# RWKV-7 chunk state kept without its last decay, and the guard of k's norm inside the product with 1/norm

## The chip, the cores and the metric

The kernel runs on the eight cores of one Trainium2 chip, one batch element per core, with no traffic between cores. A core has five engines that run their own instruction streams and wait for each other by semaphores: PE (matmul), DVE (VectorE), ACT (ScalarE), POOL (GpSimd) and SP (DMA issue). A matmul writes to PSUM; the other engines read it from there, POOL excepted. The time is the device time of the slowest core, in microseconds (us). Less is better.

## The reference

The reference is a two-layer encoder trunk on an input of 8 x 2048 x 1024. The change touches the RWKV-7 time mixing of layer 0, eight heads of 64 channels. Cut to what matters:

```python
def rwkv7_step(S, inp):
    r_t, w_t, k_t, v_t, kk_t, a_t = inp
    sa = jnp.einsum("bhvk,bhk->bhv", S, -kk_t)
    S = (S * w_t[:, :, None, :] + jnp.einsum("bhv,bhk->bhvk", sa, kk_t * a_t)
         + jnp.einsum("bhv,bhk->bhvk", v_t, k_t))
    y = jnp.einsum("bhvk,bhk->bhv", S, r_t)
    return S, y

kk = heads(k * k_k)
kk = kk / jnp.maximum(jnp.sqrt(jnp.sum(kk * kk, axis=-1, keepdims=True)), 1e-12)
```

The state S is 64 x 64 per head and is carried over 2048 steps. Around it stand projections, two low-rank products, the decay `exp(-exp(..))`, a group norm of y, a bonus term and a gate. The rest of the trunk (four SwiGLU feed-forward blocks, an RG-LRU branch, a stick-breaking attention layer, sandwich norms) is the same in both kernels.

## The kernel before

The program is a row of stages with barriers between: feed-forward, the input norm, RG-LRU, the low-rank products (`lora`), RWKV (`*_rwkv`), output projection, two feed-forward blocks, attention, feed-forward. Nothing overlaps across a barrier.

**Units.** The RWKV stage works through 16 units. A unit is a pair of heads (`hp`, 128 channels on the partitions) and 512 tokens (`q`), in 8 chunks of 64 tokens. Unit u has `hp = u % 4` and `q = u // 4`, so the state of a head pair goes from unit u - 4 to unit u.

**The order.** `rwkv_order` writes down one list of steps, and every engine walks through it with its own part of each step. A unit has a front part (`FRONT`: projections `pr`, `pk`, `pv`, the normed key `kk`, `nrm`, `kn`, the sum of log decays `cum`, and `til`), a middle (`MIDDLE`: masked products `mN`, `mQ`, `mL`, `mB`, `mK` and the five doublings `s1` to `x5` of a triangular inverse) and a back (`BACK`: `u0`, `m1`, `gt`, `rm`, the chunk steps `c0` to `c7`, `y`, group norm and output). `LAGS` sets the middle 1.2 and the back 2.35 units behind the front, and the list is sorted by these positions. So between two chunk steps of unit u stand steps of the middle of unit u + 1 and of the front of unit u + 2 or u + 3. An engine takes its instructions strictly in that order.

**The chunk loop.** For chunk c, PE adds `GT` times the state before (in bf16, `PB[c - 1]`, or `Pn` for chunk 0) to the columns of chunk c in PSUM bank 7 (L1419), where `gather` has left the chunk's own contributions. DVE then makes the state after the chunk, (PSUM + old state) times the decay of the chunk, `ECE[:, c]`. It does so with three instructions: `PB` in bf16 for the matmuls (L1629), `Pf` in float32 for the next chunk (L1631), both as PSUM x ECE + `DPf`, and then `DPf`, which is `Pf` times the decay of the next chunk (L1635). The `DPf` of chunk 0 is made in step `rm` (L1621), behind the sum `RT2` (L1617). PE waits for `Pf` of chunk c - 1 before it starts chunk c (L1416), and step `y` waits for `Pf6` (L1426).

**The norm of k.** POOL multiplies k by `k_k` (L1261), ACT squares it (L1482), PE sums the squares over a head (step `nrm`), DVE takes the larger of that and 1e-24 and moves it from PSUM to SBUF (L1579), ACT makes the logarithm and exp(-0.5 x) of it (L1485, L1487), and DVE multiplies k by it (step `kn`, L1583). POOL starts on that result with L1278, followed by L1285, L1288 and L1289. `til` on DVE makes `At` (L1589) and `Bt` (L1592).

**The decays.** DVE's scan L1575 makes the running sum, ACT the exponentials, and POOL copies the last column of each chunk into `ECE` (L1273), of which there are three. POOL's L1266 and L1269 stand before that copy.

In the names of the profile `area` is the shared buffer of the middle and back tiles, `XT` the one from which most tiles of the front are carved, and `ps` is PSUM. L1602 are the masked products, L1611 the updates of the triangular inverse, L1316 the matmul of both kinds, L1348 the projections.

## Time and profile before

| | us |
|---|---|
| median of the runs shown | 4201.46 |
| lowest and highest | 4198.26, 4513.43 |
| the profiled execution, its time | 4202.91 |
| its span, first to last instruction, slowest core | 4201.9 |
| spans of the eight cores | 4177.4 to 4201.9 |
| RWKV stage within it (848 to 1420) | 572 |

The page of the profile gives PE 3269.7 us busy (78% of the span), DVE 1792.6 (43%), ACT 1816.8 (43%) and POOL 484.0 (12%) for the whole. Such a share is a mean over stages with different limits, so it says little about one of them. In the feed-forward stages PE is busy for nearly all the time. In the RWKV stage no engine is, and there the time line of each engine has to be read together with the waits: a row names what ended the idle time before an instruction.
### The profile page before, as it was taken

The page shows a single profiled execution, that of the slowest core. Times are in us where ns is not written, and L with a number is a line of the kernel's source. Part 1 is how long each engine was busy: PE and PEld are TensorE (multiplying, and loading weights), DVE is VectorE, ACT ScalarE, POOL GpSimd, SP SyncE. Part 2 cuts the span into 40 slices and gives each one's busy share as a digit, 9 for nine tenths or more (in the row PEclk, how much of TensorE's full clock was granted, in tenths as well). Part 3 has the DMA queues.
Part 4 walks back from the last instruction along what each step waited for, and adds up shares of the span by engine and source line. Part 5 has one row for each costly group of instructions (what it writes and reads, how often), then busy time and mean ns, then how long its engine had stood idle before and what let it go on. Part 6 is the DMA issues. An engine that isn't in the chain of part 4 may idle for free.

```text
span 4201.9 us, 62273 instructions; the slowest of 8 cores (4177.4 to 4201.9 us)
## 1 busy us (share of the span) xinstructions
PE 3269.7 (78%) x22426; PEld 1519.0 (36%) x22736; DVE 1792.6 (43%) x2889; ACT 1816.8 (43%) x2359; POOL 484.0 (12%) x661
## 2 busy tenths in 40 slices
PE   6999824467776369999999995877786756579997
PEld 2444301135545224444444442432332221134443
DVE  2232235457777241242322223466665655432313
ACT  2322126555554141223231210548789899623221
...
DMA packets 103098, 247.27 MB, mean 59 GB/s; under 512 B 28688, under 2 KB 35088, under 8 KB 100752
## 3 DMA queue, kind: packets, MB, share of 16 engines
...
## 4 chain that ended last, share of the span: by engine, by line
PE 63%; ACT 11%; DVE 11%; issue 9%; DMA 3%; POOL 1%; DVEq 0%; ACTq 0%; SPq 0%; another core or an unknown queue 0%; POOLq 0%
PE ps L229 14%; PE ps L234 14%; PE ps L249 14%; ACT E L935 3%; ACT ATT L953 3%; PE ps L1348 2%; PE ps L849 2%; PE ps L1316 2%; PE ps L174 2%; DVE ACC L1038 2%; PE ps L840 1%; ACT SQ L166 1%; PE ps L857 1%; PE ps L449 1%; PE ps L890 1%
## 5 line engine op out<-in xcount | busy, mean ns | idle before, releaser
L313 DVE TENSOR_TENSOR ACTT<-SG,ps 128x512 bf16<-128x512 f32 x352 | 241.9, 687 | 1156.3 <-PE ps L234 1085.9
L229 PE MATMUL ps<-HT,WIN 128*128 128x512 bf16 x2760 | 663.8, 381 | 12.9 <-DVE HT L300 9.8
L276 ACT ACTIVATE SG<-ps 128x512 f32<-128x512 f32 x352 | 210.0, 597 | 1066.6 <-PE ps L229 1056.2
L234 PE MATMUL ps<-HT,WIN 128*128 128x512 bf16 x2760 | 661.0, 379 | 3.1
L249 PE MATMUL ps<-ACTT,WOUT 128*128 128x512 bf16 x2760 | 607.3, 379 | 2.9
L229 PEld LDWEIGHTS ps<-HT,WIN 128*128 128x128 bf16 x2816 | 276.4, 98 | 346.3 <-issue 17.4
L234 PEld LDWEIGHTS ps<-HT,WIN 128*128 128x128 bf16 x2816 | 275.8, 98 | 333.0 <-issue 1.4
L249 PEld LDWEIGHTS ps<-ACTT,WOUT 128*128 128x128 bf16 x2816 | 275.5, 98 | 332.2
L953 ACT ACTIVATE ATT<-ps 128x1024 bf16<-128x1024 f32 (+2 forms) x320 | 282.4, 883 | 124.2 <-PE ps L890 114.5
L935 ACT ACTIVATE E<-ps 128x1024 f32<-128x1024 f32 (+2 forms) x320 | 284.4, 889 | 84.2 <-PE ps L873 82.9
L1038 DVE TENSOR_TENSOR ACC<-ACC,SP 128x1024 f32<-128x1024 f32 (+2 forms) x224 | 266.6, 1190 | 116.1 <-ACT SP L945 116.0
L945 ACT ACTIVATE SP<-E 128x1024 bf16<-128x1024 f32 (+2 forms) x320 | 297.0, 928 | 43.6 <-ACT E L935 0.9
L881 PE MATMUL ps<-SP,ntri 128*128 128x512 bf16 (+3 forms) x620 | 177.5, 367 | 175.5 <-ACT SP L945 174.1
L201 POOL DMA_DIRECT2D WIN<-l_ffn_w_in x176 | 93.3, 534 | 1256.4 <-PE ps L234 1089.6
L174 PE MATMUL ps<-SQ,ones_m 128*128 128x512 bf16 x314 | 105.2, 492 | 149.9 <-ACT SQ L166 149.7
L1316 PE MATMUL ps<-area 64*64 64x64 bf16 x4864 | 157.5, 219 | 72.8 <-DVE area L1602 51.2
L890 PE MATMUL ps<-ACCB,nones 128*128 128x512 bf16 (+2 forms) x502 | 149.8, 380 | 71.2 <-DVE ACCB L1044 70.4
L1044 DVE CAST ACCB<-ACC 128x1024 bf16<-128x1024 f32 (+2 forms) x256 | 164.9, 644 | 45.4 <-DVE ACC L1038 29.2
L284 ACT ACTIVATE YT<-ps 128x512 f32<-128x512 f32 x128 | 76.4, 597 | 240.8 <-PE ps L249 233.8
L321 DVE TENSOR_TENSOR YT<-YT,ps 128x512 f32<-128x512 f32 x128 | 88.1, 688 | 216.4 <-PE ps L249 209.3
L1316 PEld LDWEIGHTS ps<-area 64*64 64x64 bf16 x4864 | 133.2, 132 | 85.9 <-issue 83.4
L209 POOL DMA_DIRECT2D WOUT<-l_ffn_w_out x128 | 67.8, 535 | 646.3 <-PE ps L249 626.7
...
## 6 DMA issues: line engine op xcount, KB each, us to landing
...
WOUT<-l_ffn_w_out POOLq DMA_DIRECT2D x128, 352.0 KB, 5.3
...
```

The source lines that it names most:

```text
L174: mm = k.nc.tensor.matmul(k.PS[6 + n % 2][:, :], lhsT=k.ones_m[:, :], rhs=k.SQ[n % 2][:, kc, :], start=(kc == 0), stop=(kc == 7))
L229: m = mm(k.PS[i % 2][:, :], lhsT=win[:, kc, 0:128], rhs=ht[:, kc, cols], start=(kc == 0), stop=(kc == 7))
L234: m = mm(k.PS[2 + i % 2][:, :], lhsT=win[:, kc, 128:256], rhs=ht[:, kc, cols], start=(kc == 0), stop=(kc == 7))
L249: m = mm(k.PS[4 + q % 2][:, :], lhsT=wout[:, jj, :], rhs=k.ACTT[:, jj, cols], start=(jj == 0), stop=(jj == 10))
L276: nc.scalar.activation(out=k.SG[i % 2][:, :], in_=k.PS[i % 2][:, :], func=AF.Silu).then_inc(*k.s("silu").inc(i))
L313: nc.vector.tensor_tensor(out=k.ACTT[:, jj, sb * 512:(sb + 1) * 512], in0=k.SG[i % 2][:, :], in1=k.PS[2 + i % 2][:, :], op=ALU.mult).then_ ...
L890: m = mm(k.P8[:, z + h, c1:512], lhsT=k.nones[:, :], rhs=later[:, h, c1:512], start=False, stop=True, skip_group_check=True)
L935: f(out=k.E[i % 2][:, :, c0:512], in_=k.P8[:, 2 * (i % 3):2 * (i % 3) + 2, c0:512], func=AF.Exp).then_inc(*k.s("e").inc(i))
L945: f(out=k.SP[i % 4][:, :, c0:512], in_=k.E[i % 2][:, :, c0:512], func=AF.Ln, bias=1.0).then_inc(*k.s("ln").inc(i))
L953: f(out=k.ATT[i % 3][:, :, c0:512], in_=k.P8[:, 2 * (i % 3):2 * (i % 3) + 2, c0:512], func=AF.Exp).then_inc(*k.s("att").inc(i))
L1038: v.tensor_tensor(out=k.ACC[:, :, c1:512], in0=k.ACC[:, :, c1:512], in1=sp[:, :, c1:512], op=ALU.add).then_inc(*k.s("acc").inc(i))
L1316: m = mm(out[hs, CH[c]], lhsT=lhs[hs, CH[c]], rhs=rhs[hs, CH[c]], start=True, stop=True)
```

## The change

The float32 state is kept without its last decay, in `ST`. A chunk then takes two instructions on DVE. The update is ST = ST x (decay of the chunk before) + PSUM, and the scaling is PB = ST x (decay of this chunk), in bf16, which waits for the update. `Pf`, `DPf` and the extra scaling in step `rm` are gone. PE waits for `Pb` instead of `Pf`. For chunk 0 the decay is the last one of unit u - 4, so `ECE` is kept for seven units instead of three, or the constant 1 in the first four units.

In the norm, ACT takes the logarithm straight from PSUM, with a tiny bias, and DVE's maximum is dropped. The guard becomes a minimum of 1/norm with 1e12, inside the instruction that multiplies k by 1/norm. The PSUM bank of the norm is given free by ACT's logarithm instead of DVE's maximum.

```diff
@@ fills_of @@
     if st == "nrm":
-        return [("f", "NRM", ("rv", (u, "max")))]
+        return [("f", "NRM", ("ra", (u, "nln")))]
@@ pool_rwkv, step kh @@
             pool.wait_ge(*rg((u, "KH1")))
+            pool.wait_ge(*rv((u, "k")))
             tt(out=F["KH"], in0=F["KH"], in1=F["k"], op=ALU.mult).then_inc(*rg.inc((u, "KH")))
             pool.wait_ge(*ra((u, "EC")))
-            if u >= 3:
-                pool.wait_ge(*rv((u - 3, "Pf7")))
-            nc.gpsimd.tensor_copy(out=k.ECE[u % 3][:, :], in_=k.ECX[:, :, 64]).then_inc(*rg.inc((u, "ECE")))
+            if u >= 4:
+                pool.wait_ge(*rv((u - 3, "S0")))
+            nc.gpsimd.tensor_copy(out=k.ECE[u % 7][:, :], in_=k.ECX[:, :, 64]).then_inc(*rg.inc((u, "ECE")))
@@ pe_rwkv, steps gt, c and y @@
-                pe.wait_ge(*rv((u - 1, "Pf7")))
+                pe.wait_ge(*rv((u - 1, "S7")))
...
-                pe.wait_ge(*rv((u, f"Pf{c - 1}") if c else (u - 4, "Pf7")))
+                pe.wait_ge(*rv((u, f"Pb{c}") if c else (u - 4, "Pb8")))
...
-            pe.wait_ge(*rv((u, "Pf6")))
+            pe.wait_ge(*rv((u, "Pb7")))
@@ act_rwkv, step nrm @@
-            act.wait_ge(*rv((u, "max")))
-            f(out=F["RN"], in_=F["RN"], func=AF.Ln, scale=2.0 ** 30).then_inc(*ra.inc((u, "nln")))
+            act.wait_ge(*rp((u, "NRM")))
+            if u > 0:
+                act.wait_ge(*rv((u - 1, "KKN")))
+            f(out=F["RN"], in_=bank("NRM"), func=AF.Ln, scale=2.0 ** 38, bias=k.tiny[:, 0:1]).then_inc(*ra.inc((u, "nln")))
             act.wait_ge(*ra((u, "nln")))
-            f(out=F["RN"], in_=F["RN"], func=AF.Exp, scale=-0.5, bias=k.half30[:, 0:1]).then_inc(*ra.inc((u, "RN")))
+            f(out=F["RN"], in_=F["RN"], func=AF.Exp, scale=-0.5, bias=k.half38[:, 0:1]).then_inc(*ra.inc((u, "RN")))
@@ dve_rwkv @@
-        elif st == "nrm":
-            dve.wait_ge(*rp((u, "NRM")))
-            v.tensor_scalar(out=F["RN"], in0=bank("NRM"), scalar1=1e-24, scalar2=None,
-                            op0=ALU.max).then_inc(*rv.inc((u, "max")))
         elif st == "kn":
             dve.wait_ge(*ra((u, "RN")))
-            v.tensor_tensor(out=F["KKN"], in0=F["KKN"], in1=F["RN"], op=ALU.mult).then_inc(*rv.inc((u, "KKN")))
+            v.scalar_tensor_tensor(out=F["KKN"], in0=F["RN"], scalar=1e12, in1=F["KKN"], op0=ALU.min,
+                                   op1=ALU.mult).then_inc(*rv.inc((u, "KKN")))
...
             v.tensor_tensor(out=Z["RT2"], in0=X["Rt"], in1=bank("RM"), op=ALU.add).then_inc(*rv.inc((u, "RT2")))
-            dve.wait_ge(*rg((u, "ECE")))
-            if u >= 4:
-                dve.wait_ge(*rv((u - 4, "Pf7")))
-            v.tensor_scalar(out=k.DPf[:, :], in0=k.Pf[hp][:, :], scalar1=k.ECE[u % 3][:, 0:1], scalar2=None,
-                            op0=ALU.mult).then_inc(*rv.inc((u, "DP0")))
         elif st[0] == "c" and st[1:].isdigit():
             c = int(st[1])
-            new = k.PS[H_BANK][:, CH[c]]
-            ece = k.ECE[u % 3][:, c:c + 1]
+            ece = k.ECE[u % 7][:, c:c + 1]
+            before = k.ECE[u % 7][:, c - 1:c] if c else k.ECE[(u - 4) % 7][:, 7:8] if u >= 4 else k.one_f[:, 0:1]
             dve.wait_ge(*rp((u, st)))
-            dve.wait_ge(*rv((u, f"DP{c}")))
-            v.scalar_tensor_tensor(out=k.PB[:, c, :] if c < 7 else k.Pn[hp][(q + 1) % 2][:, :], in0=new, scalar=ece,
-                                   in1=k.DPf[:, :], op0=ALU.mult, op1=ALU.add).then_inc(*rv.inc((u, f"Pb{c + 1}")))
-            v.scalar_tensor_tensor(out=k.Pf[hp][:, :], in0=new, scalar=ece, in1=k.DPf[:, :], op0=ALU.mult,
-                                   op1=ALU.add).then_inc(*rv.inc((u, f"Pf{c}")))
-            if c < 7:
-                dve.wait_ge(*rv((u, f"Pf{c}")))
-                v.tensor_scalar(out=k.DPf[:, :], in0=k.Pf[hp][:, :], scalar1=k.ECE[u % 3][:, c + 1:c + 2], scalar2=None,
-                                op0=ALU.mult).then_inc(*rv.inc((u, f"DP{c + 1}")))
+            if c == 0:
+                dve.wait_ge(*rg((u, "ECE")))
+            if c > 0 or u >= 4:
+                dve.wait_ge(*rv((u, f"Pb{c}") if c else (u - 4, "Pb8")))
+            v.scalar_tensor_tensor(out=k.ST[hp][:, :], in0=k.ST[hp][:, :], scalar=before, in1=k.PS[H_BANK][:, CH[c]],
+                                   op0=ALU.mult, op1=ALU.add).then_inc(*rv.inc((u, f"S{c}")))
+            dve.wait_ge(*rv((u, f"S{c}")))
+            v.tensor_scalar(out=k.PB[:, c, :] if c < 7 else k.Pn[hp][(q + 1) % 2][:, :], in0=k.ST[hp][:, :], scalar1=ece,
+                            scalar2=None, op0=ALU.mult).then_inc(*rv.inc((u, f"Pb{c + 1}")))
```

The step order of `rwkv_order` is the same. What changes in DVE's queue is shown at two places of one unit. The first is chunks 0 and 1 with what stands around them, before:

```order
L1611 TENSOR_TENSOR area<-area,ps 128x512 [waits s_rp,s_rg]
L1629 SCALAR_TENSOR_TENSOR PB<-ps,ECE,DPf 128x64 [waits s_rp,s_rv]
L1631 SCALAR_TENSOR_TENSOR Pf<-ps,ECE,DPf 128x64
L1635 TENSOR_SCALAR DPf<-Pf,ECE 128x64 [waits s_rv]
L1579 TENSOR_SCALAR XT<-ps 128x512 [waits s_rp]
L1629 SCALAR_TENSOR_TENSOR PB<-ps,ECE,DPf 128x64 [waits s_rp,s_rv]
L1631 SCALAR_TENSOR_TENSOR Pf<-ps,ECE,DPf 128x64
L1635 TENSOR_SCALAR DPf<-Pf,ECE 128x64 [waits s_rv]
L1602 TENSOR_TENSOR area<-ps,mask 128x512 [waits s_rp]
```

The same place with the change (line numbers are those of the changed kernel; s_rp is PE's semaphore, s_rv DVE's own, s_rg POOL's):

```order
L1612 TENSOR_TENSOR area<-area,ps 128x512 [waits s_rp,s_rg]
L1629 SCALAR_TENSOR_TENSOR ST<-ST,ECE,ps 128x64 [waits s_rp]
L1632 TENSOR_SCALAR PB<-ST,ECE 128x64 [waits s_rv]
L1629 SCALAR_TENSOR_TENSOR ST<-ST,ECE,ps 128x64 [waits s_rp,s_rv]
L1632 TENSOR_SCALAR PB<-ST,ECE 128x64 [waits s_rv]
L1603 TENSOR_TENSOR area<-ps,mask 128x512 [waits s_rp]
```

Chunks 0 and 1 now follow each other with nothing between, since the maximum stood there. The second place is chunks 4 and 5, before:

```order
L1635 TENSOR_SCALAR DPf<-Pf,ECE 128x64 [waits s_rv]
L1602 TENSOR_TENSOR area<-ps,mask 128x512 [waits s_rp]
L1583 TENSOR_TENSOR XT<-XT 128x512 [waits s_ra]
L1611 TENSOR_TENSOR area<-area,ps 128x512 [waits s_rp]
L1629 SCALAR_TENSOR_TENSOR PB<-ps,ECE,DPf 128x64 [waits s_rp,s_rv]
```

and with the change:

```order
L1632 TENSOR_SCALAR PB<-ST,ECE 128x64 [waits s_rv]
L1603 TENSOR_TENSOR area<-ps,mask 128x512 [waits s_rp]
L1583 SCALAR_TENSOR_TENSOR XT<-XT 128x512 [waits s_ra]
L1612 TENSOR_TENSOR area<-area,ps 128x512 [waits s_rp]
L1629 SCALAR_TENSOR_TENSOR ST<-ST,ECE,ps 128x64 [waits s_rp,s_rv]
```

The three wide instructions between the chunks are the same; the product with 1/norm (L1583) has another form, and the last scaling before them is now the one that PE waits for.

## Rows read from the trace of the kernel before

**Rows 1.** Page of the profile: the profiled execution and its slowest core

```profile
span 4201.9 us, 62273 instructions; the slowest of 8 cores (4177.4 to 4201.9 us)
```

**Rows 2.** Table by stretches: the RWKV stage (start:end, length, busy us, clock)

```profile
848.00:1420.00 572.00, 393.36 (x9151) 273.94 (x9200) 389.07 (x864) 290.97 (x503) 184.97 (x160) 0.69 0.01 2
```

**Rows 3.** Waits in the RWKV stage: us in total, times, longest

```profile
PE ps L1419 <- DVE Pf L1631: 66.2, 95, 1.8
...
DVE PB L1629 <- PE ps L1419: 4.9, 22, 0.2
...
DVE XT L1583 <- ACT XT L1487: 3.4, 1, 3.4
```

**Rows 4.** DVE's time line, one unit: start, length, line, operation, out<-in [idle before]

```profile
1177.80 0.69 DVE L1617 TENSOR_TENSOR area<-XT,ps 128x512 bf16<-128x512 bf16 x1 [2.21 <-PE ps L1316]
1178.40 0.85 DVE L1621 TENSOR_SCALAR DPf<-Pf,ECE 128x64 f32<-128x64 f32 x1
1179.18 1.21 DVE L1575 TENSOR_TENSOR_SCAN XT<-mask,XT 128x512 f32<-128x512 bf16 x1
...
1180.89 0.27 DVE L1629 SCALAR_TENSOR_TENSOR PB<-ps,ECE,DPf 128x64 bf16<-128x64 f32 x1
1181.08 0.27 DVE L1631 SCALAR_TENSOR_TENSOR Pf<-ps,ECE,DPf 128x64 f32<-128x64 f32 x1
1181.46 0.26 DVE L1635 TENSOR_SCALAR DPf<-Pf,ECE 128x64 f32<-128x64 f32 x1
1181.63 0.69 DVE L1579 TENSOR_SCALAR XT<-ps 128x512 f32<-128x512 f32 x1
1182.23 0.28 DVE L1629 SCALAR_TENSOR_TENSOR PB<-ps,ECE,DPf 128x64 bf16<-128x64 f32 x1
...
1184.92 0.28 DVE L1629 SCALAR_TENSOR_TENSOR PB<-ps,ECE,DPf 128x64 bf16<-128x64 f32 x1
...
1185.97 0.28 DVE L1629 SCALAR_TENSOR_TENSOR PB<-ps,ECE,DPf 128x64 bf16<-128x64 f32 x1 [0.22 <-PE ps L1419]
...
1187.32 0.68 DVE L1583 TENSOR_TENSOR XT<-XT 128x512 f32<-128x512 f32 x1
...
1188.52 0.28 DVE L1629 SCALAR_TENSOR_TENSOR PB<-ps,ECE,DPf 128x64 bf16<-128x64 f32 x1
...
1189.57 0.28 DVE L1629 SCALAR_TENSOR_TENSOR PB<-ps,ECE,DPf 128x64 bf16<-128x64 f32 x1
...
1190.15 0.54 DVE L1635 TENSOR_SCALAR DPf<-Pf,ECE 128x64 f32<-128x64 f32 x1
1190.61 1.72 DVE L1589 TENSOR_TENSOR XT<-XT,ECX 128x512 bf16<-128x512 f32 x1
...
1194.52 0.27 DVE L1629 SCALAR_TENSOR_TENSOR Pn<-ps,ECE,DPf 128x64 bf16<-128x64 f32 x1
```

**Rows 5.** PE's time line in the same unit

```profile
1185.54 0.26 PE L1419 MATMUL ps<-PB,area 64*64 64x64 bf16 x2 [0.15 <-DVE Pf L1631]
...
1194.75 0.75 PE L1316 MATMUL ps<-area 64*64 64x64 bf16 x16 [1.92 <-DVE area L1602]
```

**Rows 6.** Groups of DVE instructions in the stage: busy us, mean ns

```profile
L1651 DVE SCALAR_TENSOR_TENSOR XT<-XT,LNG 128x512 f32<-128x512 f32 x16 | 11.9, 744 | 8.7 <-POOL XT L1299 8.7
```

**Rows 7.** Line 1621, the scaling ahead of a unit: ns min/median/max

```profile
L1621 DVE TENSOR_SCALAR DPf<-Pf,ECE x16: 248/852/858, 909.1 to 1401.8; 128x64 f32<-128x64 f32 x16
```

**Rows 8.** POOL's time line in the same unit

```profile
1177.94 1.27 POOL L1269 TENSOR_TENSOR XT<-XT 128x512 f32<-128x512 f32 x1
...
1188.15 1.26 POOL L1278 TENSOR_TENSOR XT<-XT 128x512 f32<-128x512 f32 x1 [6.72 <-ACT area L1509]
1189.38 1.27 POOL L1285 TENSOR_TENSOR XT<-XT 128x512 bf16<-128x512 f32 x1
```

**Rows 9.** Time lines at 881 us: a scan on DVE

```profile
882.37 1.51 DVE L1575 TENSOR_TENSOR_SCAN XT<-mask,XT 128x512 f32<-128x512 bf16 x1
```

**Rows 10.** POOL's time line at the same place

```profile
881.54 1.26 POOL L1269 TENSOR_TENSOR XT<-XT 128x512 f32<-128x512 f32 x1
```

More of the change, by code:

```diff
@@ L1160, in dve_lora @@
     for hp in range(4):
-        v.memset(k.Pf[hp][:, :], 0.0)
+        v.memset(k.ST[hp][:, :], 0.0)
         v.memset(k.Pn[hp][0][:, :], 0.0)
@@ L1248, in pool_rwkv @@
     pool, nc, rg = k.pool, k.nc, k.s("rg")
-    tt, ts = nc.gpsimd.tensor_tensor, nc.gpsimd.tensor_scalar
+    tt = nc.gpsimd.tensor_tensor
     ra, rv, rp = k.s("ra"), k.s("rv"), k.s("rp")
@@ L1254, in pool_rwkv @@
         X = k.X[u % 3]
-        col = lambda n: k.PH[:, hp, n:n + 1]
         if st == "kk":
@@ L1260, in pool_rwkv @@
                 pool.wait_ge(*rg((u - 1, "BA")))
-            ts(out=F["KKN"], in0=F["k"], scalar1=col(5), scalar2=None, op0=ALU.mult).then_inc(*rg.inc((u, "KKN")))
+            nc.gpsimd.tensor_scalar(out=F["KKN"], in0=F["k"], scalar1=k.PH[:, hp, 5:6], scalar2=None,
+                                    op0=ALU.mult).then_inc(*rg.inc((u, "KKN")))
         elif st == "kh":
@@ L1617, in dve_rwkv @@
             v.tensor_tensor(out=Z["RT2"], in0=X["Rt"], in1=bank("RM"), op=ALU.add).then_inc(*rv.inc((u, "RT2")))
[L1618 to L1622 removed]
         elif st[0] == "c" and st[1:].isdigit():
             c = int(st[1])
[L1625 to L1626 removed]
+            ece = k.ECE[u % 7][:, c:c + 1]
+            before = k.ECE[u % 7][:, c - 1:c] if c else k.ECE[(u - 4) % 7][:, 7:8] if u >= 4 else k.one_f[:, 0:1]
             dve.wait_ge(*rp((u, st)))
[L1628 to L1636 removed]
+            if c == 0:
[7 more added lines that the diff above has]
+                            scalar2=None, op0=ALU.mult).then_inc(*rv.inc((u, f"Pb{c + 1}")))
+        elif st == "bn":
+            dve.wait_ge(*rp((u, "BN")))
+            v.tensor_tensor(out=Z["BN"], in0=X["VT"], in1=bank("BN"), op=ALU.mult).then_inc(*rv.inc((u, "bn")))
         elif st == "mean":
@@ L1644, in dve_rwkv @@
             v.tensor_tensor(out=Z["d"], in0=bank("Y"), in1=Z["mean"], op=ALU.subtract).then_inc(*rv.inc((u, "d")))
-        elif st == "bn":
-            dve.wait_ge(*rp((u, "BN")))
-            v.tensor_tensor(out=Z["BN"], in0=X["VT"], in1=bank("BN"), op=ALU.mult).then_inc(*rv.inc((u, "bn")))
         elif st == "out":
@@ L1689, in home_rwkv @@
     k.ECX = t("ECX", [128, 8, 65])
-    k.ECE = [t("ECE", [128, 8]) for _ in range(3)]
+    k.ECE = [t("ECE", [128, 8]) for _ in range(7)]
     k.CL = t("CL", [128, 12])
-    k.Pf = [t("Pf", [128, 64]) for _ in range(4)]
+    k.ST = [t("ST", [128, 64]) for _ in range(4)]
     k.Pn = [[t("Pn", [128, 64], BF16) for _ in range(2)] for _ in range(4)]
-    k.DPf = t("DPf", [128, 64])
     k.PB = t("PB", [128, 7, 64], BF16)
@@ L1801, in home @@
     k.gneps = t("gneps", [128, 1])
-    k.half30 = t("half30", [128, 1])
+    k.half38 = t("half38", [128, 1])
+    k.tiny = t("tiny", [128, 1])
     k.P8 = k.es.enter_context(nc.psum_tensor("ps", [128, 8, 512], F32))
@@ L1977, in dve_program @@
     v.memset(k.gneps[:, :], GN_EPS)
-    v.memset(k.half30[:, :], 15.0 * math.log(2.0))
+    v.memset(k.half38[:, :], 19.0 * math.log(2.0))
+    v.memset(k.tiny[:, :], 2.0 ** -63)
     v.memset(k.ones_bf[:, :], 1.0).then_inc(*k.s("ones").inc(0))
```

4 lines of the change are left out of this document (2 added, 2 removed).

## The prediction

> **What bounds the kernel now.** I read the kernel stage by stage, since the change touches one stage only. The page gives the span, 4201.9 us [rows 1]; the run that was profiled took 4202.9 us, and the median of the runs shown is 4201.5 us, so a difference worked out on the span can be taken from the median. The table by stretches gives the stage: 572 us for 16 units, with DVE busy for 389 us and PE for 393 us [rows 2]. Neither is full, so the stage is a chain that passes from engine to engine, and the waits tell where. PE waits 66.2 us, in 95 places, for DVE's `Pf` of the chunk loop, while DVE waits for the chunk matmul only 4.9 us, in 22 places [rows 3]. The time line of DVE in one unit [rows 4] shows why. From `RT2` at 1177.80 to `At` and `Bt` at 1190.61 its instructions stand end to end: DVE is the chain there. The rest of the unit, from one `RT2` back to the projections, is a chain over PE, ACT and POOL, which ends at `RT2` with 2.21 us of idle DVE, and which the change does not touch. What matters is when PE gets the mask product behind `At` and `Bt` (its wait of 1.92 us for L1602 in [rows 5]), since the projections of the next unit stand behind it in PE's queue.
>
> **The hand-over of a chunk.** With nothing between two chunks, one turn takes 1.05 us: `PB` at 1184.92, `PB` again at 1185.97 [rows 4]. It is made of the second update 0.20 us later (as 1180.89 to 1181.08), its 0.28 us to 1185.39, the matmul at 1185.54 (0.15 us later), and 0.43 us from there to DVE's next instruction [rows 4, 5]. After the change the second instruction depends on the first. The trace has that distance: `Pf` at 1181.08, the dependent `DPf` at 1181.46, 0.38 us instead of 0.20. A scaling of 128x64 takes 0.26 us where nothing disturbs it. No row shows one that writes bf16; `PB` (bf16) takes 0.27 us and `Pf` (f32) 0.27 us, so the type costs nothing there, and I take 0.25. The other bound is 0.85 us, what the scaling in line 1621 takes in the median [rows 7]. The new turn is 0.38 + 0.25 + 0.15 + 0.43 = 1.21 us; I use 1.20.
>
> **DVE's own time for a chunk.** Before: 0.20 for `PB`, 0.38 for `Pf` up to the dependent `DPf`, 0.17 for that one, together 0.75 us of its queue (1180.89 to 1181.63). After: 0.38 + 0.17 = 0.55 us. A chunk costs the larger of 1.20 us and 0.55 us plus the work placed behind it.
>
> **Step by step through the unit of [rows 4]**, start to start:
> - `DPf` before the scan goes. It held DVE from 1178.40 to 1179.18, but only because POOL's L1269 ran until 1179.21 [rows 8]. The scan then starts inside that POOL operation. A scan that did so at 882.37 took 1.51 us and ended 1.08 us after POOL's operation of 881.54 (which ended at 882.80), instead of the 1.21 us of a free one [rows 4, 9, 10]. So it would end at 1179.21 + 1.08 = 1180.29 instead of 1180.39: -0.10, not -0.78. A stall moves from a small instruction to the next one. Minimum and median of that line, 0.25 and 0.85 us [rows 7], tell the two kinds of unit apart: I count 10 units of the held kind and 6 of the free one, where the removal saves 0.16.
> - Chunk 0 to 1: 1.34 before, with the `max` of the norm (0.60 of the queue) between. That goes, and the turn decides: 1.20, -0.14.
> - Chunks 1 to 3: 2.69 before (1182.23 to 1184.92), with one 512-wide instruction of 0.60 behind each. After, 0.55 + 0.60 = 1.15, less than a turn: 2.40, -0.29.
> - Chunk 3 to 4: nothing between, 1.05 before, 1.20 after: +0.15.
> - Chunk 4 to 5: 2.55 before with three 512-wide instructions behind it. The chunk gives 0.20 back; the product with 1/norm, 0.68 us at 1187.32, becomes a form with three operands, and the like of it in line 1651 takes 0.744 [rows 6]: +0.06. Together -0.14.
> - So chunk 5 starts 0.52 us early, at 1188.00. Its scaling, at 1188.38, falls into POOL's L1278, which also starts earlier, at about 1187.6, and ends at 1188.87. It is held: `DPf` at 1190.15 took 0.54 us and ended as POOL's L1285 did (1189.38 + 1.27 = 1190.65) [rows 8], although the next POOL operation followed directly. So it ends at 1188.92 and chunk 6 starts at 1189.50, 0.07 earlier than 1189.57. Its scaling is held again until 1190.14.
> - `At` starts at 1190.06 instead of 1190.61: **-0.55 us** for the unit. `Bt` and the mask product follow unchanged, and PE gets it 0.55 us sooner.
> - Chunk 7 (1194.52): 0.55 instead of 0.39, since it had two updates and no scaling behind them. +0.16, behind the mask product. Only the `x5` update and the mean wait for it, beside the projections on PE: counted at nothing. If that cover is gone, it costs 0.16 a unit, 2.6 us in all.
>
> ACT takes the logarithm of the norm straight from PSUM, a DVE instruction sooner. DVE waits for 1/norm in one place only, for 3.4 us, in the first unit [rows 3]; elsewhere it is there in time, and what ACT gains or loses is worth nothing. In the first unit the `max` lay on that path: -0.7 us. The queue of ECE buffers (7 instead of 3) and the later release of the norm's PSUM bank (by ACT instead of DVE) touch no wait of [rows 3]: nothing. POOL has the same instructions.
>
> **Sum.** 14 of the 16 units have a front part of a later unit in them: 10 at -0.55 and 4 at about -0.60, -7.9 us. The first front, -0.7. The 15th unit has fewer instructions between its chunks: -0.3. The last has none: 7 turns at +0.15, less the 0.25 us scaling, +0.8. Together -8.1 us. 4202.9 becomes 4194.8 and the median 4201.5 becomes **4193 us**.
>
> **A rule against a row.** A wait on an instruction of the same engine costs 0.18 us here: 0.38 from `Pf` to the waiting `DPf` against 0.20 from `PB` to `Pf` without one [rows 4]. The Trainium skill (VectorE: DVE Perf Modes, The DRAIN you can't avoid) says that a semaphore between chained Vector operations costs nothing extra. I go by the row; what the rule would give is the first rival.
>
> **The rivals.**
> 1. *The dependent scaling starts like a free one*, 0.20 us after the update. Then a chunk takes 0.37 us of DVE and a turn 1.02 us. The five distances from chunk 0 to 5 are 1.02, 1.02, 1.02, 1.05 and 2.37 us instead of 1.20, 1.20, 1.20, 1.20 and 2.41: another -0.7, some -1.3 us a unit and -18 us in all, 4183 us. The rows speak against it, since every `DPf` after a `Pf` stands 0.38 us off. Chance 0.1.
> 2. *The time is given back in the next stretch.* `At` comes earlier, but PE, ACT and POOL start the next unit no sooner: the projections, the table loads or POOL's four operations set the pitch. Then the unit stays as it is, 4200 to 4203 us. For it speaks that DVE sits idle for a third of a unit; against it, that PE waits 1.92 us for the mask product [rows 5], more than 0.55. Chance 0.22.
> 3. *Slower: POOL does not let the scaling in.* Place: chunks 5 and 6, where POOL runs four operations in a row from L1278. The scaling is now what PE waits for; before, it stood beside the matmul. If it were held through two POOL operations, to 1190.1 in chunk 5, chunk 6 would start at 1190.7, its scaling would end after 1192, and `At` would start some 1.5 us late: 14 x 1.5 = +21, 4222 us. It decides from the point at which the two together are held for more than 0.6 us longer than I have it. Against it is the row at 1190.15, which got in between two POOL operations. Chance 0.08. The Trainium skill (VectorE: DVE Perf Modes, What auto-detection actually checks) has one-source instructions between SBUF tiles use both ports whatever the type; by that the bf16 scaling is held as the f32 one is.
> 4. *All of DVE's saving counts.* Some 8 x 0.20 + 0.60 + 0.16 = 2.4 us a unit, -38 us, 4163 us. It needs the turn of 1.20 us to be hidden everywhere; chunk 3 to 4 has nothing to hide it. Chance 0.05.
>
> **How the numbers follow.** My forecast (4187 to 4199 us) has 0.55. With rival 1 and rival 2 that makes 0.87; the range from 4181 to 4204 us holds these, and leaves out rivals 3 and 4. It also takes the 0.16 us of chunk 7, and 2 us of scatter between runs. A difference of under 2%, 84 us, cannot be told from none, and no case reaches that: faster 0.01, same 0.98, slower 0.01.
>
> **What would show it.** In the changed profile: update to scaling 0.38 us apart; 1.20 us between chunks 0, 1, 2, 3, 4; PE's wait for the loop still near 66 us or above; scans of 1.8 us or more in 10 units; scalings of 0.5 us in chunks 5 and 6; the stage some 8 us shorter. The forecast is wrong if `At` is not earlier against `RT2`, or if it is and the next `RT2` isn't.

## The result, and the profile after

The changed kernel took 4194.1 us in the median of 20 runs, with 4185.6 the lowest. Against runs of the kernel before on the same chip its ratio is 0.9972 (95% interval 0.9962 to 0.9981), which on 4201.5 us is 11.8 us less (8 to 16). The ratio leaves out executions in which one half of the chip ran at a lower clock; medians of all runs hold them and can't be compared. The forecast was 8.1 us less.

The page after, its table by stretches for the RWKV stage (start:end, length, then busy us of PE, PEld, DVE, ACT and POOL, and PE's granted clock) and its waits there (us in total, times, longest), slowest core:

```profile
span 4187.6 us, 62424 instructions; the slowest of 8 cores (4174.2 to 4187.6 us)
```

```profile
848.00:1420.00 572.00, 399.85 (x9200) 268.10 (x9200) 358.77 (x721) 290.08 (x505) 189.42 (x168) 0.71 0.02 6
```

```profile
PE ps L1419 <- DVE PB L1632: 65.1, 84, 1.9
...
PE ps L1317 <- DVE area L1603: 30.9, 28, 2.5
DVE ST L1629 <- PE ps L1419: 29.5, 51, 0.6
...
DVE XT L1583 <- ACT XT L1490: 4.0, 1, 4.0
```

Against [rows 1 to 3]: DVE is busy for 30 us less, and PE waits for the chunk loop as long as before (65.1 for 66.2). Now DVE waits for the chunk matmul too, 29.5 us where it was 4.9: what DVE saves beyond the turn of a chunk comes back as that wait. The place of L1583's one wait is the first unit still, and it is longer.

DVE's time line of one unit (start, length, line, operation, out<-in, idle before), to set beside [rows 4]:

```profile
1171.81 0.69 DVE L1618 TENSOR_TENSOR area<-XT,ps 128x512 bf16<-128x512 bf16 x1 [2.21 <-PE ps L1317]
1172.42 1.88 DVE L1578 TENSOR_TENSOR_SCAN XT<-mask,XT 128x512 f32<-128x512 bf16 x1
1174.22 0.66 DVE L1612 TENSOR_TENSOR area<-area,ps 128x512 bf16<-128x512 bf16 x1
1174.80 0.27 DVE L1629 SCALAR_TENSOR_TENSOR ST<-ST,ECE,ps 128x64 f32<-128x64 f32 x1
1175.18 0.26 DVE L1632 TENSOR_SCALAR PB<-ST,ECE 128x64 bf16<-128x64 f32 x1
1175.97 0.28 DVE L1629 SCALAR_TENSOR_TENSOR ST<-ST,ECE,ps 128x64 f32<-128x64 f32 x1 [0.54 <-PE ps L1419]
...
1177.16 0.28 DVE L1629 SCALAR_TENSOR_TENSOR ST<-ST,ECE,ps 128x64 f32<-128x64 f32 x1
...
1178.73 0.28 DVE L1629 SCALAR_TENSOR_TENSOR ST<-ST,ECE,ps 128x64 f32<-128x64 f32 x1 [0.34 <-PE ps L1317]
...
1179.96 0.28 DVE L1629 SCALAR_TENSOR_TENSOR ST<-ST,ECE,ps 128x64 f32<-128x64 f32 x1 [0.59 <-PE ps L1419]
...
1181.12 0.68 DVE L1583 SCALAR_TENSOR_TENSOR XT<-XT 128x512 f32<-128x512 f32 x1
...
1182.32 0.28 DVE L1629 SCALAR_TENSOR_TENSOR ST<-ST,ECE,ps 128x64 f32<-128x64 f32 x1
1182.70 0.56 DVE L1632 TENSOR_SCALAR PB<-ST,ECE 128x64 bf16<-128x64 f32 x1
1183.85 0.28 DVE L1629 SCALAR_TENSOR_TENSOR ST<-ST,ECE,ps 128x64 f32<-128x64 f32 x1 [0.58 <-PE ps L1419]
1184.24 0.26 DVE L1632 TENSOR_SCALAR PB<-ST,ECE 128x64 bf16<-128x64 f32 x1
1184.41 1.71 DVE L1590 TENSOR_TENSOR XT<-XT,ECX 128x512 bf16<-128x512 f32 x1
```

POOL's time line beside it:

```profile
1171.96 1.26 POOL L1270 TENSOR_TENSOR XT<-XT 128x512 f32<-128x512 f32 x1
...
1181.95 1.26 POOL L1279 TENSOR_TENSOR XT<-XT 128x512 f32<-128x512 f32 x1 [6.60 <-DVE XT L1583]
```

What the reader is to see: update to scaling 0.38 us (1174.80 to 1175.18), a turn of 1.17 us (1174.80 to 1175.97), 1.19 in the next one and 1.23 in the fourth (1178.73 to 1179.96), the first and the fourth with DVE idle before the update, the second with a 512-wide instruction in it that just fits; the scan at 1.88 us, begun inside POOL's L1270; the scaling of chunk 5 at 0.56 us, which ends near the end of POOL's L1279 (1183.21); and `At` 12.60 us behind `RT2` instead of 12.81 in [rows 4]. In this unit chunk 2 to 3 took 1.57 us: DVE sat idle for 0.34 us before the update at 1178.73, although PE began the chunk matmul in its normal place, at 1177.94, 0.40 us behind the start of the scaling. It is the same unit as in [rows 4], and it gained 0.21 us; most units of the changed kernel have 11.6 to 12.3 us.

**One table for all kernels.** The stage from its first DVE instruction on a projection to the start of the last output tile's instruction, as the mean of the eight cores of each profiled execution, is split by starts and ends of instructions in the time lines. The head up to the first `RT2` is 49.2 to 49.7 us in every kernel and has no column. The next three columns hold 13 units: `RT2` to the first projection matmul of the unit, from there to the end of the last one, and from that to the next `RT2`. Kernels are named by the labels of the experiments below.

| us | RT2 to At, per unit | RT2 to projections | first to last projection | to next RT2 | last two units | tail | stage |
|---|---|---|---|---|---|---|---|
| before | 12.65 | 242.0 | 124.3 | 69.1 | 56.0 | 18.3 | 558.9 |
| after | 12.15 | 236.6 | 121.0 | 68.3 | 55.9 | 18.9 | 550.0 |
| after_again | 12.12 | 236.5 | 121.2 | 69.3 | 55.8 | 18.9 | 551.0 |
| norm_only | 12.38 | 238.6 | 123.4 | 69.1 | 55.7 | 18.1 | 554.4 |
| chunk_only | 12.12 | 237.0 | 122.0 | 67.3 | 55.9 | 19.2 | 551.0 |
| with_dp0 | 12.53 | 241.8 | 120.7 | 68.3 | 56.2 | 19.4 | 555.9 |
| free_scale | 11.15 | 224.3 | 122.9 | 69.1 | 52.5 | 17.5 | 535.5 |
| pool_later | 11.83 | 234.4 | 121.3 | 69.0 | 56.0 | 18.9 | 549.0 |
| mean3_before | 12.65 | 244.0 | 115.5 | 69.0 | 55.2 | 19.1 | 552.0 |
| mean3_after | 12.17 | 243.3 | 106.8 | 69.9 | 55.5 | 19.7 | 544.6 |
| fill2_after | 12.15 | 240.0 | 110.2 | 69.4 | 55.1 | 19.2 | 543.6 |
| after_best | 11.85 | 237.0 | 111.2 | 68.6 | 55.1 | 19.3 | 540.4 |
| after_best_again | 11.85 | 237.2 | 111.5 | 68.6 | 55.1 | 19.3 | 541.0 |
| fill_loop | 11.69 | 233.6 | 112.2 | 73.0 | 54.6 | 19.3 | 542.3 |

So the stage is 8.9 us shorter: 5.4 come before the projections, where the forecast had all of it, and 3.3 while the projections run, where it had nothing. The span, as a mean of the eight cores, fell from 4191.4 to 4182.1 us, by 9.3; so hardly anything moved outside the stage.

### The profile page after: what moved, and what is told of

It reads as the page before. It is cut to its first block, busy times and chain, and to the rows that moved or that the text cites. A ratio compares the mean times of both kernels' runs of the same rounds, so it can differ in the third digit from the quotient of the medians.

```text
span 4187.6 us, 62424 instructions; the slowest of 8 cores (4174.2 to 4187.6 us)
## 1 busy us (share of the span) xinstructions
PE 3293.4 (79%) x22736; PEld 1510.5 (36%) x22736; DVE 1761.6 (42%) x2746; ACT 1814.5 (43%) x2359; POOL 484.2 (12%) x661
## 4 chain that ended last, share of the span: by engine, by line
PE 62%; ACT 12%; DVE 11%; issue 9%; DMA 3%; POOL 1%; DVEq 0%; ACTq 0%; SPq 0%; POOLq 0%
PE ps L229 14%; PE ps L234 14%; PE ps L249 14%; ACT E L935 3%; ACT ATT L953 3%; PE ps L849 2%; PE ps L174 2%; PE ps L1349 2%; PE ps L1317 2%; DVE ACC L1038 2%; ACT SQ L166 1%; PE ps L840 1%; PE ps L857 1%; PE ps L449 1%; PE ps L890 1%
## 5 line engine op out<-in xcount | busy, mean ns | idle before, releaser
L313 DVE TENSOR_TENSOR ACTT<-SG,ps 128x512 bf16<-128x512 f32 x352 | 242.0, 687 | 1159.1 <-PE ps L234 1096.0
L1038 DVE TENSOR_TENSOR ACC<-ACC,SP 128x1024 f32<-128x1024 f32 (+2 forms) x224 | 266.6, 1190 | 115.5 <-ACT SP L945 115.5
L890 PE MATMUL ps<-ACCB,nones 128*128 128x512 bf16 (+2 forms) x512 | 153.0, 383 | 67.3 <-DVE ACCB L1044 67.1
L1317 PE MATMUL ps<-area 64*64 64x64 bf16 x4864 | 152.9, 217 | 52.5 <-DVE area L1603 30.9
```

The costliest lines, as they stand in the source:

```text
L313: nc.vector.tensor_tensor(out=k.ACTT[:, jj, sb * 512:(sb + 1) * 512], in0=k.SG[i % 2][:, :], in1=k.PS[2 + i % 2][:, :], op=ALU.mult).then_ ...
L890: m = mm(k.P8[:, z + h, c1:512], lhsT=k.nones[:, :], rhs=later[:, h, c1:512], start=False, stop=True, skip_group_check=True)
L1038: v.tensor_tensor(out=k.ACC[:, :, c1:512], in0=k.ACC[:, :, c1:512], in1=sp[:, :, c1:512], op=ALU.add).then_inc(*k.s("acc").inc(i))
L1317: m = mm(out[hs, CH[c]], lhsT=lhs[hs, CH[c]], rhs=rhs[hs, CH[c]], start=True, stop=True)
```

## The experiments

The theory after the first look: the unit is shorter by the handed-over chunk loop as forecast, and the rest comes from TensorE's clock in the projections. The rivals: the norm's part does it; the scaling's dependence costs nothing; the second part is scatter.

**Each part by itself.** `norm_only` is the kernel before with the norm's edits, `chunk_only` the changed kernel without them, `after_again` the changed kernel once more.

```diff
 norm_only, against before (cut)
-            v.tensor_scalar(out=F["RN"], in0=bank("NRM"), scalar1=1e-24, scalar2=None, ...
...
-            v.tensor_tensor(out=F["KKN"], in0=F["KKN"], in1=F["RN"], op=ALU.mult)
+            v.scalar_tensor_tensor(out=F["KKN"], in0=F["RN"], scalar=1e12, in1=F["KKN"], op0=ALU.min, op1=ALU.mult)
...
+            f(out=F["RN"], in_=bank("NRM"), func=AF.Ln, scale=2.0 ** 38, bias=k.tiny[:, 0:1])
```

> The norm's edits alone, on the chunk loop of before. Theory A (DVE's queue and the turn decide, as in the forecast): with the maximum gone chunk 0 to 1 falls from 1.34 us to the old turn of 1.05 us and nothing else moves, so RT2 to At shortens by 0.29 us in a unit, 12.65 to about 12.36 us in the mean, and the stage by about 4 us, ratio to before about 0.999. The first unit's head (first k update to first RT2) stays at 49.3 us, since the maximum was not on its path. Theory B (the maximum lay on the path to 1/norm): the head would shorten by 0.7 us and At come earlier by that too. Theory C (the number of projection blocks that run at the full TensorE clock follows from how soon the block comes): the share of full-clock blocks, 1.1 of 13 a core before and 3.5 of 13 after, rises somewhat, to about 2, and each is worth some 1.8 us; if the share is chance, it can come out anywhere between 1 and 4.

> The chunk loop's edits alone, the maximum stays on DVE. Theory A: a chunk takes 0.55 us of DVE, and with the maximum behind it 1.15 us, still less than a turn of 1.20 us, so the maximum costs nothing and RT2 to At is that of the full change: 12.15 us in the mean, within 0.05. The two parts do not add: 0.29 + 0.50 would be 0.79, but the full change gives 0.50. If instead the parts add, RT2 to At is 12.4 us. Time against before: ratio 0.997 to 0.999, depending on how many projection blocks get the full clock.

> The changed kernel once more, as the measure for the others on the same chip. RT2 to At 12.15 us, stage 550 us (mean over cores), ratio to before 0.997. If the share of projection blocks at the full clock (3.5 of 13 a core) belongs to the kernel and not to the execution, it comes out between 3 and 4 again; if it is chance, it may be 1 or 5.

Ratios: norm_only 1.0027 (0.9943 to 1.0111), chunk_only 0.9963 (0.9917 to 1.0009), after_again 0.9964 (0.9925 to 1.0002). The first says nothing by its time: the interval is 17 parts in a thousand wide. Its stage can be read: `At` comes 0.27 us sooner a unit. The chunk part alone brings `At` to 12.12, all of the change's 0.50. So the parts don't add: in the changed loop the turn decides between chunks 0 and 1, and a `max` placed there lies beside it. The stage of chunk_only, 551.0, is that of after_again.

Some of the scatter between the rows of the table has nothing to do with either part. PE's time line in the kernel before, another core, shows it:

```profile
1146.44 0.38 PE L1316 MATMUL ps<-area 64*64 64x64 bf16 x13
1148.05 0.68 PE L1316 MATMUL ps<-area 64*64 64x64 bf16 x19 [1.23 <-issue]
```

PE waits for nothing that the profile shows in the midst of a product. Such gaps sum to 4.3 us a core before, 4.8 after, 5.3 in after_again and 3.1 in chunk_only. Many stand at the same place of the program in most cores of a kernel, and an edit moves them. A difference of 1 or 2 us between two stages in this table is not told from them.

**The clock of the projections.** PE's time line before the first projections of one unit, in two cores of the kernel before. Here is core 5:

```profile
992.09 0.59 PE L1438 MATMUL ps<-area,BLKM 128*128 128x512 bf16 x1 [0.41 <-ACT area L1530]
993.75 0.44 PE L1316 MATMUL ps<-area 64*64 64x64 bf16 x16 [1.08 <-DVE area L1602]
994.12 1.90 PE L1348 MATMUL ps<-HT,WH 128*128 128x512 bf16 x8
```

and here core 6, at the same place:

```profile
995.93 0.63 PE L1316 MATMUL ps<-area 64*64 64x64 bf16 x16 [2.06 <-DVE area L1602]
996.49 3.60 PE L1348 MATMUL ps<-HT,WH 128*128 128x512 bf16 x8
```

In both cores L1316 starts 16.3 us behind `RT2`. The eight matmuls take 1.90 us in one and 3.60 us in the other, the two levels of the clock, 2.4 and 1.2 GHz; and the core with the fast ones had the mean's matmul within the wait. (The record of it may be missing in core 6.) The pair is a hint and no more: over the 104 such blocks of the kernel before, a matmul of the first block takes 0.41 us on average both where the mean's matmul has a record just ahead of it and where it has none. Hence the test: two more matmuls of the mean, whose results nobody reads, in the wait of PE.

```diff
 mean3_after, against after; mean3_before has it against before
             bank = to_bank(u, "MEAN")
+            for _ in range(2):
+                mm(bank[:, :], lhsT=k.BLKM[:, :], rhs=k.Z["Yb"], start=True, stop=True)
             mm(bank[:, :], lhsT=k.BLKM[:, :], rhs=k.Z["Yb"], start=True, stop=True).then_inc(*rp.inc((u, "MEAN")))
```

> The changed kernel, with the matmul of the mean (128x512) issued three times instead of once, in a place where PE waits 0.3 to 0.5 us for DVE's mask product just before the projections. Theory C (the clock follows PE's activity before the block): with PE busy through that wait, more projection blocks run at the full clock, up to 10 of 13 a core; each is worth 1.8 us, less 13 x 0.6 us for matmuls that no longer fit into the wait, so the stage ends 3 to 8 us shorter than that of the changed kernel. Rival: the clock comes back at its own time whatever stands in that gap; then the share stays at 3.5 of 13 and the extra 1.2 us of matmul, less the wait of 0.3 to 0.5 us, cost 0.7 us a unit, some +9 us.

> The kernel before, with the matmul of the mean issued three times, as in the run on the changed kernel. Theory C holds for either chunk loop: projection time from 92.6 us to about 78 us a core, and since PE waits 1 us for DVE's mask product there, most of the extra 1.2 us is hidden: stage 559 to about 546 us, ratio to before 0.997. Rival (only the denser chunk loop of the changed kernel lets the clock come back): projection time stays above 88 us. If both kernels then have a clean clock, their stages differ by the loop alone, 5 to 6 us (mean3_after took 544.6 us).

mean3_after: 0.9954 (0.9915 to 0.9992). First to last projection falls from 121.0 to 106.8 us over the 13 units, while the stretch before it grows by 6.7, as the mask product now stands behind the extra matmuls. PE's time line of core 0 in the same unit as above:

```profile
1000.41 0.63 PE L1439 MATMUL ps<-area,BLKM 128*128 128x512 bf16 x1 [0.79 <-ACT area L1514]
1000.84 0.63 PE L1440 MATMUL ps<-area,BLKM 128*128 128x512 bf16 x1
1001.40 0.63 PE L1317 MATMUL ps<-area 64*64 64x64 bf16 x16
1001.96 1.96 PE L1349 MATMUL ps<-HT,WH 128*128 128x512 bf16 x8
```

In the kernel before the same edit gives 8.8 us there (124.3 to 115.5), less than in the changed one, with a stage 6.9 us shorter (558.9 to 552.0, where 546 was expected), and 1.0001 (0.9957 to 1.0045) in time, an interval too wide to show it. So the clock in which the projections run depends on how PE was occupied ahead of them, and this is worth up to 14 us in this column (121.0 to 106.8), of which 5 to 7 arrive in the stage. PE's granted clock in these 13 stretches, as a mean of the cores, says the same: 0.82 before, 0.91 in mean3_before, 0.86 after, 0.97 in mean3_after, while PE sits idle in them for 0.8 to 2.0 us in all. Without the new chunk loop and without filling that column reads 124.3 and 123.4; with it 121.0, 121.2, 122.0, 120.7, 122.9 and 121.3. The granted clock there is 0.82 and 0.83 without the loop and 0.86, 0.86, 0.84, 0.85, 0.83 and 0.85 with it. So the gain there goes with the chunk loop and is one of the clock, but its size, 1 to 3 us, is less firm than its sign: the kernel before has one profile only. norm_only (0.829) and free_scale (0.832) hardly differ. What in the new loop raises the clock was not separated.

**Filling without delaying.** The filling moves ahead of PE's wait for the mean's input:

```diff
 fill2_after, against after
-            pe.wait_ge(*ra((u, "Yb")))
             bank = to_bank(u, "MEAN")
+            mm(bank[:, :], lhsT=k.BLKM[:, :], rhs=k.SGL[:, 0:512], start=True, stop=True)
+            pe.wait_ge(*ra((u, "Yb")))
+            mm(bank[:, :], lhsT=k.BLKM[:, :], rhs=k.Z["Yb"], start=True, stop=True)
```

> The changed kernel with two matmuls of 128x512 added around the mean: one on constant data before PE waits for ACT's Y in bf16 (a wait of 0.41 us), one ahead of the mean itself. In the run with the mean issued three times, 7 of 13 first projection blocks a core were clean at the full clock, projection time fell from 89 to 77 us a core, but RT2 to the projections grew by 0.5 us a unit. Theory C (what PE does in the 2 us before the block decides its clock): the same two extra matmuls, one of them now inside the 0.41 us wait, give the same projection time, 77 us, with 0.2 to 0.4 us a unit less of delay: stage 540 to 543 us. Rival (the delay itself gives the clock the time to come back): the projection time rises towards 82 us as the delay shrinks, and the stage stays at 544 to 546 us.

0.9959 (0.9942 to 0.9977). It costs 3.4 us before the projections instead of 6.7 and gives 10.8 within them: stage 543.6.

**Is the scaling's dependence the price?** The scaling reads the state of another head pair, so it has nothing to wait for:

```diff
 free_scale, against after
-            dve.wait_ge(*rv((u, f"S{c}")))
-            v.tensor_scalar(out=..., in0=k.ST[hp][:, :], scalar1=ece,
+            v.tensor_scalar(out=..., in0=k.ST[(hp + 2) % 4][:, :], scalar1=ece,
```

> The changed kernel, with the scaling of a chunk reading the state of another head pair, so that it waits for nothing (its values are not those of the reference). It tells what the dependence costs. Theory A: the scaling starts 0.20 us after the update instead of 0.38 us, a turn is 1.02 us instead of 1.20 us, RT2 to At falls from 12.15 to about 11.4 us, and the last unit's tail from 18.9 to 17.7 us. Rival (the wait on an instruction of the same engine costs nothing, as the skill's page has it): the distance stays at 0.38 us and nothing changes.

0.9937 (0.9922 to 0.9953), stage 535.5: 15 us less than the changed kernel for one dependence of 0.18 us. (The run takes out the wait and the dependence on the data together; it doesn't tell them apart.) DVE's time line shows the distance:

```profile
1164.85 0.27 DVE L1629 SCALAR_TENSOR_TENSOR ST<-ST,ECE,ps 128x64 f32<-128x64 f32 x1
1165.04 0.24 DVE L1631 TENSOR_SCALAR PB<-ST,ECE 128x64 bf16<-128x64 f32 x1
1165.86 0.28 DVE L1629 SCALAR_TENSOR_TENSOR ST<-ST,ECE,ps 128x64 f32<-128x64 f32 x1 [0.58 <-PE ps L1419]
```

The scaling stands 0.19 us behind the update and a turn takes 1.01 to 1.03 us. `At` comes 1.0 us sooner a unit than in the changed kernel and 1.5 sooner than before; the first rival had 1.3. That rival's mechanism is real in size; its condition, that a waiting instruction starts like a free one, does not hold. The Trainium skill (VectorE: DVE Perf Modes, The DRAIN you can't avoid) has the semaphore between chained instructions cost nothing extra; these rows and the 15 us disagree.

**POOL in the chunk loop.** L1279 waits until the scaling of chunk 6 in the back unit beside it is through:

```diff
 pool_later, against after
         elif st == "kn":
             pool.wait_ge(*rv((u, "KKN")))
+            if u >= 2:
+                pool.wait_ge(*rv((u - 2, "Pb7")))
```

> The changed kernel, with POOL's first operation behind the product with 1/norm waiting for the scaling of chunk 6, so that the scalings of chunks 5 and 6 stand beside an idle POOL. Theory A: the scaling of chunk 5 takes 0.25 us instead of 0.56 us, chunk 6 starts 1.20 us after chunk 5 instead of 1.53 us, so At starts some 0.3 us sooner. Bt waits for POOL's result, now 1.3 us after At's start at the earliest, but At itself no longer runs beside four operations in a row: I expect Bt to end 0 to 0.8 us later and the stage to be between -2 and +8 us. Rival (the scaling is long for another reason than POOL): it stays at 0.56 us.

0.9968 (0.9955 to 0.9980). The scaling of chunk 5 and the turn behind it, DVE's time line (lines are two further down here):

```profile
1184.07 0.27 DVE L1631 SCALAR_TENSOR_TENSOR ST<-ST,ECE,ps 128x64 f32<-128x64 f32 x1
1184.44 0.25 DVE L1634 TENSOR_SCALAR PB<-ST,ECE 128x64 bf16<-128x64 f32 x1
1185.28 0.28 DVE L1631 SCALAR_TENSOR_TENSOR ST<-ST,ECE,ps 128x64 f32<-128x64 f32 x1 [0.58 <-PE ps L1421]
```

Away from POOL it takes 0.25 instead of 0.56 us and the turn 1.21 instead of 1.53 (1182.32 to 1183.85 above). `At` comes 0.32 us sooner. Half of that arrives at the projections, 2.2 us for 13 units, as `Bt` now waits for POOL.

The other way round, an extra scaling ahead of the scan, as in step `rm` before, whose result is unused:

```diff
 with_dp0, against after
             v.tensor_tensor(out=Z["RT2"], in0=X["Rt"], in1=bank("RM"), op=ALU.add).then_inc(*rv.inc((u, "RT2")))
+            v.tensor_scalar(out=k.DPf[:, :], in0=k.ST[hp][:, :], scalar1=k.ECE[u % 7][:, 0:1], scalar2=None, ...
```

> The changed kernel with a scaling of 128x64 ahead of the scan again (its result is used by nobody). Theory A (a stall passes from the small instruction to the next): in the units where POOL's operation is under way it takes 0.85 us and the scan 1.21 us instead of 1.88 us, and RT2 to At grows by 0.10 us only; in the others it costs 0.16 us. Stage +1.5 us against the changed kernel. Rival (the removal was worth its whole 0.78 us): RT2 to At grows by 0.5 us in the mean, stage +7 us.

0.9972 (0.9931 to 1.0014). In the unit above it holds DVE for 0.85 us and the scan returns to 1.21: update `X` starts 2.51 us behind `RT2` instead of 2.41, the 0.10 of the forecast. But `At` came 0.38 us later in the mean and the stage is 5.9 us longer, where 1.5 was expected and the rival had 7. The excess lies in units 1, 5, 9 and 13, where `At` came 13.0 to 13.6 us behind `RT2`; the other ten units of the 14 have 12.15 us in the mean against 12.10 in the changed kernel. DVE's time line in one of the four:

```profile
1221.89 0.28 DVE L1631 SCALAR_TENSOR_TENSOR ST<-ST,ECE,ps 128x64 f32<-128x64 f32 x1 [0.58 <-PE ps L1419]
1222.63 1.04 DVE L1634 TENSOR_SCALAR PB<-ST,ECE 128x64 bf16<-128x64 f32 x1 [0.46 <-DVE ST L1631]
```

and POOL's:

```profile
1221.22 1.26 POOL L1286 TENSOR_TENSOR XT<-XT 128x512 bf16<-128x512 f32 x1
1222.44 1.18 POOL L1289 TENSOR_TENSOR XT<-XT,ECX 128x512 bf16<-128x512 f32 x1
```

At 0.38 us behind the update the scaling would have started at 1222.27, 0.17 us ahead of L1289. It started at 1222.63, 0.36 us late, and lasted until L1289 was over (1223.67 against 1223.62). The effect is that of the third rival, met in another kernel, but the lateness is not POOL's. In most of the other ten units the scaling of chunk 6 had the same 0.16 us ahead of the same operation, started on time and took 0.25 or 0.26 us, as it did in the changed kernel at 1184.24. And a dependent scaling starts 0.36 us late elsewhere too, with POOL idle. In the kernel before, DVE's time line:

```profile
1283.74 0.27 DVE L1631 SCALAR_TENSOR_TENSOR Pf<-ps,ECE,DPf 128x64 f32<-128x64 f32 x1
1284.47 0.25 DVE L1635 TENSOR_SCALAR DPf<-Pf,ECE 128x64 f32<-128x64 f32 x1 [0.46 <-DVE Pf L1631]
```

and in the changed kernel:

```profile
1221.19 0.25 DVE L1632 TENSOR_SCALAR Pn<-ST,ECE 128x64 bf16<-128x64 f32 x1 [0.46 <-DVE ST L1629]
```

These places are the same in all eight cores of a kernel and other ones in another kernel. The long chunk 2 to 3 of the unit shown above, 1.57 us for 1.23, has the same size, and may be the same thing: it stands in the same unit of all cores and again in after_again and pool_later. The changed kernel has four such delays between its chunks ahead of `At` (units 0, 4, 8 and 12, 0.2 to 0.35 us each), the kernel before two. So the 1.04 us are a lateness of 0.36 us, whose cause stays open, that put the scaling inside one operation of POOL, and POOL held it until its end.

**Filling and the later POOL together**, once and again, and with more filling inside the chunk loop:

```diff
 after_best: pool_later and fill2_after together; fill_loop adds, in PE's chunk step
+            if c in (1, 2, 6, 7):
+                bank = to_bank(u, "Y")
+                for _ in range(2 if c == 6 else 1):
+                    mm(bank[:, :], lhsT=k.BLKM[:, :], rhs=k.SGL[:, 0:512], start=True, stop=True)
```

> The changed kernel with two edits together: the two filling matmuls around the mean, and POOL waiting for the scaling of chunk 6. Alone they gave stages of 543.6 and 549.0 us against 550.5 (mean of two runs of the changed kernel). The filling acts on the clock of the projections, the wait on DVE's chunk loop, so they should add: stage 541 to 542 us, ratio to before 0.994 to 0.996. If both act through the clock, or if POOL's later operations delay what the filled block waits for, it stays at 543 to 545 us.

> after_best with five more 128x512 matmuls on constant data a unit, one ahead of PE's wait in chunks 1, 2 and 7 and two in chunk 6, where PE waits 0.5 to 1.4 us for the scaling. Theory C: with PE busy through the loop too, the clock is high before the projections in nearly all units: projection time 77 us or less, and the products of the loop run at the full clock: stage 536 to 540 us. Rival: the extra matmuls (0.4 us each at the low clock) come out longer than some waits and delay the turn, by up to 0.1 us in four chunks, and the clock of the projections is no better than in after_best: stage 542 to 547 us.

> The same kernel as the combined one before (the changed kernel, POOL's L1281 waits for the scaling of chunk 6, two filling matmuls around the mean), run again on its own. If its gain over the changed kernel comes from its edits, the stage stays at 540 to 542 us in the mean of the cores, against 550 to 551 of the changed kernel's two profiles, with the projections busy for 78 to 81 us in the 13 blocks, and the ratio to the kernel before is 0.994 to 0.996. If the gain was where that one execution happened to fall, the stage is 546 us or more and the ratio near 0.997.

after_best: 0.9953 (0.9936 to 0.9970) and again 0.9958 (0.9942 to 0.9973), stage 540.4 and 541.0 against 550.0 and 551.0. Their stage, 18 us under the kernel before, repeats within 0.6 us. By the ratios it is 18 to 20 us under the kernel before and 6 to 8 under the changed one, though the intervals still touch the changed kernel's; against the second measurement of the changed kernel, after_again, it is 3 to 5. The stage's 10 us are the firmer number. This is the version to keep. fill_loop gives 0.9952 (0.9931 to 0.9973) and a stage of 542.3, and so wins nothing over it: the projections come 3.4 us sooner, but the stretch behind them grows by 4.4 us. PE's time line in one unit shows what grew:

```profile
1165.39 0.32 PE L1319 MATMUL ps<-area 64*64 64x64 bf16 x8
1167.58 0.68 PE L1319 MATMUL ps<-area 64*64 64x64 bf16 x24 [1.88 <-issue]
```

It is a gap of the kind shown above, in the midst of a product and with the granted clock at 1.00. Such gaps stand at three places behind the projections, the same in all eight cores, and sum to 5.2 us there, against 1.4 in after_best. So the clock is not what took the gain back. What makes the gaps, and whether the added matmuls do, stays open.

Left open: the old loop with PE waiting for `PB` instead of `Pf` was not tried. PE would then write bank 7 while DVE's second update reads it. The new loop reads PSUM once and so lets PE start behind the bf16 result; whether the old one could have done so is not shown.

## Why the prediction was right or wrong

- **Hand-over of a chunk**, 0.38 us to the scaling and 1.20 a turn: right, 0.38 and 1.17 to 1.23.
- **The scan inside POOL's operation**, 1.89 us long and 0.10 gained: right, 1.88, and with_dp0 shows the 0.10 in the unit worked through. Scans of 1.8 us or more stood in 7 to 9 of the 16 units of a core; the forecast had 10.
- **Chunk 5's scaling held until POOL is through**, 0.54: right, 0.56. Chunk 6's I had held too; it took 0.26, with no effect on `At`, which starts 0.56 us after the update either way. What the forecast did not have is chunk 2 to 3 at 1.57 us: by that the unit on which it was worked out gained 0.21 us and not 0.55.
- **The product with 1/norm**, +0.06 from line 1651's 0.744 us: wrong. Line 1583 took 0.681 us as before. The source rows (min/median/max ns) say so:

```profile
L1583 DVE SCALAR_TENSOR_TENSOR XT<-XT x16: 681/681/691, 871.1 to 1343.7; 128x512 f32<-128x512 f32 x16
```

- **-0.55 us a unit**, 14 units, -7.9: the term was mis-sized. To `At` it is 0.50 in the mean of the 14 units (0.13 up to chunk 0, 0.18 from there to chunk 4 where the forecast had 0.28, 0.20 from 4 to 5 where it had 0.14, nothing behind that); at the projections 5.4 us for 13 units, 0.42 each. The other 0.08 are not lost on DVE, where `At` to the mask product is 3.31 us in both kernels, but on PE behind it; by what I have not shown.
- **First front, -0.7**: wrong. ACT's order there, before:

```profile
864.83 1.28 ACT L1493 ACT_TABLE_LOAD   x1 [1.18 <-DVE XT L1575]
...
866.66 0.61 ACT L1495 ACTIVATE XT<-XT 128x512 f32<-128x512 f32 x1
867.18 0.61 ACT L1485 ACTIVATE XT<-XT 128x512 f32<-128x512 f32 x1
```

  and after:

```profile
867.19 1.28 ACT L1496 ACT_TABLE_LOAD   x1 [1.19 <-DVE XT L1578]
...
869.02 0.61 ACT L1498 ACTIVATE XT<-XT 128x512 f32<-128x512 f32 x1
869.54 0.67 ACT L1488 ACTIVATE XT<-ps,tiny 128x512 f32<-128x512 f32 x1
```

  The logarithm stands behind the table load and the two exponentials, which wait for the scan; it never waited for `max`. DVE, freed of `max`, waits 4.0 us instead of 3.4. I took the wait of [rows 3] for the chain and did not look at what ACT did in it.
- **15th unit and last unit**, -0.3 and +0.8: -0.05 for the last two before the tail, +0.6 in the tail. Right in sign and near in size.
- **"The rest of the unit ... which the change does not touch"**: the step that failed. First to last projection fell by 3.3 us with the same instructions, as the granted clock in it rose from 0.82 to 0.86. The forecast had put this stretch at nothing and had no term for TensorE's clock.
- The sum of the terms that I had comes to -5.4 - 0.1 + 0.6 = -4.9 us instead of -8.1; the clock adds -3.3, the stretch behind the projections -0.8 (inside its scatter) and the head +0.1: -8.9 in the stage. That the forecast's 8.1 lies near this is luck: its own terms were 3.2 us too large, and what it had left out made up for them. The ratio's -11.8 us (8 to 16) is of the slowest core over the whole kernel; its interval holds the stage's 8.9 and the 9.3 of the mean span, and nothing was found beyond them.
- **The rivals.** The time was not given back; the dependence cost what the rows said; POOL let the scaling in, as none of the 1024 scalings of the eight cores took over 0.57 us (with_dp0 and pool_later have some of 1.03 to 1.08); DVE's saving did not all count: it went into the 29.5 us of waiting for L1419. The Trainium skill (VectorE: DVE Perf Modes, What auto-detection actually checks) makes the two-port mode of a one-source instruction depend on its tiles lying in SBUF and on their shape, not on the type. By that a bf16 scaling should be held like an f32 one; the trace agrees, with 0.567 us in the longest of L1632 against 0.255 in the median.
